# The last expert's rows are added by products with ones and zeros, and the final norm joins the experts' stage

## The diff under test

The last expert's rows are no longer scattered. The residual without them is reloaded during the last expert's products; then, for each of four tiles of 128 tokens, a 66x128 matrix of ones and zeros (token number equal to row number, `hot`) times the scaled rows (in two parts, `y_split`) is added to the reloaded rows from PSUM. `final_stage` is removed: its work for the norms and the memory products moves into `experts_stage` as `FinalWork`, behind each engine's work for the experts, with no boundary between. The memory weights are asked for two pieces earlier, the first weight blocks of `mixing_stage` when the last piece has been used. The keys' own norms and turns (`MemoryKeys`) move into "out2", where they go with its steps, and "out2" uses 6 PSUM banks where it used 8.

```diff
+def memory_keys(m, rows, keys, at):
+    k = MemoryKeys(m, "mk1", 1, rows, keys, None, (6, 7), at)
+    on_tensor = lambda pe: {12: [lambda: k.turn(pe)]}
+    on_scalar = lambda act: {2: [lambda: k.squares(act)], 9: [lambda: k.scale(act)], 16: [lambda: k.take(act)]}
+    on_vector = lambda dve: {7: [lambda: k.invert(dve)]}
+    return on_tensor, on_scalar, on_vector
...
-def experts_stage(m, at, memory, grow):
+class FinalWork:
+    def __init__(self, m, x, gained, r, hn, mem_split, mk_rows, mv, weights, grow, numbers, y_split, hot, row, junks, at,
+                 slots, used):
+        self.m, self.x, self.gained, self.r, self.hn, self.grow, self.numbers = m, x, gained, r, hn, grow, numbers
+        self.y_split, self.hot, self.row, self.junks, self.used = y_split, hot, row, junks, used
+        self.ss = m.area("fin_ss", [P, 2, 4], at)
+        names = ("cleared numbered row_ready hot_ready y_high y_low added summed taken squared act_squared gained root "
+                 "inverse variance root2 inverse2 normed turned evicted")
+        self.s = {name: m.sem("fin_" + name) for name in names.split()}
+        self.loaded = [m.sem(f"fin_loaded{t}") for t in range(4)]
+        def take(dst):
+            return lambda step, u, psum: m.nc.scalar.activation(dst[:, u, :], psum, ACT.Copy)
+        jobs = [dict(kind="tokens", act=None, split=lambda k: mem_split[:, k], tiles=TILES2[:2], engine="act",
+                     take=take(dst), early=True) for dst in (mk_rows, mv)]
+        self.g = KeptGemm(m, "mem1", jobs, slots, 4, (0, 1, 14, 15), weights)
+    def pair(self, t):
+        return 6 - 2 * (t % 2)
+    def load(self, sp):
+        m = self.m
+        sp.dma_start(self.numbers[:], m.dram["numbers"].to_broadcast([CAP, SEQ])).then_inc(self.s["numbered"], 16)
+        sp.wait_ge(m.scattered, 16 * (NE - 1))
+        for t in range(4):
+            sp.dma_start(self.x[:, t, :], m.resid[META + t * P:META + (t + 1) * P, :]).then_inc(self.loaded[t], 16)
+        sp.dma_start(self.grow[:], m.dram["final_norm_g"].unsqueeze(0).to_broadcast([P, D])).then_inc(m.grow_loaded, 16)
+    def on_tensor(self, pe):
+        m, s, ps = self.m, self.s, self.m.ps
+        def place(t):
+            if t == 0:
+                pe.wait_ge(s["hot_ready"], 1)
+                pe.wait_ge(s["y_low"], 2)
+            if t >= 2:
+                pe.wait_ge(s["summed"], t - 1)
+            for half in range(2):
+                for part in range(2):
+                    ins = pe.matmul(ps[:, self.pair(t) + half, :], self.hot[:, t * P:(t + 1) * P],
+                                    self.y_split[part][:, half * 512:(half + 1) * 512], start=part == 0, stop=part == 1)
+            ins.then_inc(s["added"], 1)
+        def turn(u):
+            t, half = divmod(u, 2)
+            pe.wait_ge(s["normed"], t + 1)
+            if u >= 2:
+                pe.wait_ge(s["evicted"], u - 1)
+            if u == 0:
+                pe.wait_ge(s["summed"], 4)
+            for k in range(4):
+                f = 4 * half + k
+                ins = pe.transpose(ps[:, 4 + u % 2, k * P:(k + 1) * P], self.x[:, t, f * P:(f + 1) * P], m.ident)
+            ins.then_inc(s["turned"], 1)
+        work = {1: [lambda: place(0), lambda: place(1)], 2: [lambda: place(2)], 4: [lambda: place(3)]}
+        for u in range(8):
+            work.setdefault(12 + u // 2, []).append(lambda u=u: turn(u))
+        self.g.products(pe, work)
+    def on_scalar(self, act):
+        m, s, g, ss, r, nc = self.m, self.s, self.g, self.ss, self.r, self.m.nc
+        n_steps = len(g.steps)
+        count = 0
+        def square(which, t, rows):
+            nonlocal count
+            nc.scalar.activation(self.junks[1][:], rows[:, t, :], ACT.Square, scale=D ** -0.5,
+                                 accum_out=ss[:, which, t:t + 1]).then_inc(s["act_squared"], 1)
+            count += 1
+            act.wait_ge(s["act_squared"], count)
+        for i in range(3):
+            g.high_of(act, i)
+        act.wait_ge(*self.used)
+        for half in range(2):
+            nc.scalar.activation(self.y_split[0][:, half * 512:(half + 1) * 512], m.ps[0:CAP, 4 + half, :], ACT.Copy,
+                                 scale=m.gates[:, NE - 1:NE]).then_inc(s["y_high"], 1)
+        for i in range(3, 8):
+            g.high_of(act, i)
+        act.wait_ge(s["cleared"], 1)
+        for t in range(4):
+            act.wait_ge(s["summed"], t + 1)
+            square(0, t, self.x)
+            if t % 2:
+                act.wait_ge(s["gained"], t)
+                square(1, t - 1, self.gained)
+            g.high_of(act, 8 + t)
+        nc.scalar.activation(r[:, 0, 0, :], ss[:, 0, :], ACT.Sqrt, bias=m.eps[:, 0:1]).then_inc(s["root"], 1)
+        act.wait_ge(s["variance"], 1)
+        nc.scalar.activation(r[:, 1, 0, :], r[:, 0, 1, :], ACT.Sqrt, bias=m.eps[:, 0:1]).then_inc(s["root2"], 1)
+        act.wait_ge(s["inverse2"], 1)
+        act.wait_ge(s["gained"], 4)
+        for t in range(4):
+            nc.scalar.activation(self.x[:, t, :], self.gained[:, t, :], ACT.Copy,
+                                 scale=r[:, 2, 0, t:t + 1]).then_inc(s["normed"], 1)
+            g.high_of(act, 12 + t)
+        for unit in g.units:
+            g.take(act, unit)
+    def on_vector(self, dve):
+        m, s, g, ss, r, nc = self.m, self.s, self.g, self.ss, self.r, self.m.nc
+        step = m.dve_steps.on(dve)
+        nc.vector.memset(ss[:], 1.0).then_inc(s["cleared"], 1)
+        nc.vector.tensor_copy(self.row[:], m.rows[:, NE - 1:NE]).then_inc(s["row_ready"], 1)
+        dve.wait_ge(s["numbered"], 16)
+        dve.wait_ge(s["row_ready"], 1)
+        nc.vector.tensor_scalar(self.hot[:], self.numbers[:], self.row[:, 0:1], None, ALU.is_equal).then_inc(s["hot_ready"], 1)
+        for i in (0, 1):
+            g.dve_low(dve, i)
+        dve.wait_ge(s["cleared"], 1)
+        for half in range(2):
+            dve.wait_ge(s["y_high"], half + 1)
+            c = slice(half * 512, (half + 1) * 512)
+            nc.vector.scalar_tensor_tensor(
+                out=self.y_split[1][:, c], in0=m.ps[0:CAP, 4 + half, :], scalar=m.gates[:, NE - 1:NE],
+                in1=self.y_split[0][:, c].bitcast(F32), op0=ALU.mult, op1=ALU.subtract).then_inc(s["y_low"], 1)
+        dve.wait_ge(m.grow_loaded, 16)
+        for t in range(4):
+            dve.wait_ge(self.loaded[t], 16)
+            dve.wait_ge(s["added"], t + 1)
+            rows = self.x[:, t, :].rearrange("p (a c) -> p a c", a=2)
+            nc.vector.tensor_tensor(rows, m.ps[:, self.pair(t):self.pair(t) + 2, :], rows, ALU.add).then_inc(s["summed"], 1)
+            dve.wait_ge(s["summed"], t + 1)
+            nc.vector.tensor_tensor(self.gained[:, t, :], self.x[:, t, :], self.grow[:], ALU.mult).then_inc(s["gained"], 1)
+            if t % 2:
+                dve.wait_ge(s["gained"], t + 1)
+                nc.vector.tensor_tensor_reduce(
+                    out=self.junks[0][:], in0=self.gained[:, t, :], in1=self.gained[:, t, :], scale=1.0 / D, scalar=0.0,
+                    op0=ALU.mult, op1=ALU.add, accum_out=ss[:, 1, t:t + 1]).then_inc(s["squared"], 1)
+                dve.wait_ge(s["squared"], t // 2 + 1)
+        dve.wait_ge(s["root"], 1)
+        step(nc.vector.reciprocal(r[:, 1, 1, :], r[:, 0, 0, :]))
+        step(nc.vector.tensor_tensor(r[:, 0, 1, :], ss[:, 1, :], r[:, 1, 1, :], ALU.mult))
+        nc.vector.tensor_tensor(r[:, 0, 1, :], r[:, 0, 1, :], r[:, 1, 1, :], ALU.mult).then_inc(s["variance"], 1)
+        dve.wait_ge(s["root2"], 1)
+        step(nc.vector.reciprocal(r[:, 2, 1, :], r[:, 1, 0, :]))
+        nc.vector.tensor_tensor(r[:, 2, 0, :], r[:, 2, 1, :], r[:, 1, 1, :], ALU.mult).then_inc(s["inverse2"], 1)
+        dve.wait_ge(*g.low_done(7))
+        dve.wait_ge(*g.low_done(1))
+        for u in range(8):
+            half = u % 2
+            dve.wait_ge(s["turned"], u + 1)
+            bank = m.ps[:, 4 + u % 2, :].rearrange("p (k c) -> p k c", k=4)
+            gain = spread(m.colrange("a_norm", KD)[:, 4 * half:4 * half + 4], P)
+            nc.vector.tensor_tensor(self.hn[:, 4 * half:4 * half + 4, (u // 2) * P:(u // 2 + 1) * P], bank, gain,
+                                    ALU.mult).then_inc(s["evicted"], 1)
+            if u in (1, 3):
+                g.dve_low(dve, 14 if u == 1 else 15)
+def experts_stage(m, at, memory, final):
...
@@ -1392,6 +1565,7 @@
     rows_in = m.area("ex_rows_in", [CAP, 1], at, U32)
     rows_out = m.area("ex_rows_out", [CAP, 1], at + 32, U32)
     gate = m.area("ex_gate", [CAP, 1], at + 64)
+    row = m.area("fin_row", [CAP, 1], at + 96)
     high_done = m.sem("ex_high_done")
     low_done = m.sem("ex_low_done")
     used = m.sem("ex_pieces_used")
@@ -1414,6 +1588,16 @@
     pool_passed = m.sem("ex_pool_waits_passed")
     quarter = lambda bank: bank[:, 0:4 * CAP].rearrange("p (k c) -> p k c", k=4)
+    at -= 5 * size
+    y_split = [m.area(f"fin_y{i}", [CAP, D], at - 12288 + 8192 * i, F32R) for i in range(2)]
```

(58 more changed lines are left out.)

## The program it belongs to

```python
def expert_choice_ffn(h, w_router, w_gate, w_up, w_down):      # h: 528 x 1024, 16 experts
    ...
        g, idx = lax.top_k(aff.T, cap)                         # cap = 66 rows for each expert
        xg = hs[idx]
        ...
        y = jnp.einsum('ecf,efd->ecd', jax.nn.silu(a) * u, w_down)
        y = y * g[..., None].astype(y.dtype)
        out = jnp.zeros((L, D), y.dtype).at[idx.reshape(-1)].add(y.reshape(-1, D))

# first_block, end
        h = h + expert_choice_ffn(...)
    y = rms_norm(h, final_norm_g)
    return y[:, N_META:, :]                                    # 512 x 1024

# second_block
    mem_n = rmsnorm(mem, mem_norm)                             # 256 x 1024
    for layer in range(DEPTH_2):                               # 2 layers
        mk, mv = memory_kv(mem_n, mem_w_kv[layer], mem_k_gain[layer])
        # layer 0: mlstm_layer, starts with rmsnorm(x, a_norm), ends with x + (...) @ w_out
        # layer 1: mla_layer, reads mk, mv of layer 1

def memory_kv(mem_n, w_kv, k_gain):
    mk, mv = split_cols(mem_n @ w_kv, [MEM_WIDTH, MEM_WIDTH])
    mk = rmsnorm(mk.reshape(bsz, nm, MEM_HEADS, MEM_HEAD_DIM), k_gain)
    return mk, mv.reshape(bsz, nm, MEM_HEADS, MEM_HEAD_DIM)
```

## Where the time went without the edit

| | us |
|---|---|
| median of 3 runs | 2412.07 (2405.59 to 2413.85) |
| the profiled execution's own time | 2414.9 |
| its span | 2413.0 |
| TensorE busy | 2252.2 (93% of the span) |
| VectorE busy | 1704.1 (71%) |
| ScalarE busy | 1405.9 (58%) |
| GpSimd busy | 298.3 (12%) |

### Profiler output for the unedited kernel

One profiled execution on the slowest core, in us unless ns is written; L12 is line 12 of the kernel. 1 busy time (PEld: TensorE's weight loads), 2 busy tenths in 40 slices (PEclk: granted clock), 3 DMA queues, 4 the chain that ended last, 5 costly groups with the idle time before them and its releaser, 6 DMA issues. The chain is left out here.

```text
span 2413.0 us, 31507 instructions
## 1 busy us (share of the span) xinstructions
PE 2252.2 (93%) x11325; PEld 1624.8 (67%) x11325; DVE 1704.1 (71%) x2206; ACT 1405.9 (58%) x1845; POOL 298.3 (12%) x141
## 2 busy tenths in 40 slices
PE   5998897899999999999999999799999987989989
PEld 5996666455555556555555565477797776877767
DVE  4426645689888998888888988645755546785654
ACT  3334445577767777677767776555455444665543
POOL 0007102011111111111111110120000000020000
PEclk9999897899999999999999999899999998999999
DMA  3232023799999999999999999512221130131200
GB/s 122 76 105 88 18 84 113 283 360 381 375 373 375 367 381 375 370 383 369 378 370 371 380 377 364 213 53 87 88 71 53 53 127 27 55 115 45 105 1 35
DMA packets 175241, 504.82 MB, mean 209 GB/s; under 512 B 12960, under 2 KB 53568, under 8 KB 175152
## 3 DMA queue, kind: packets, MB, share of 16 engines
q1 hardware_dynamic: 171568, 494.98, 55.4%
q0 software_dynamic: 3584, 8.66, 1.6%
HBM read 492.85 MB, written 10.75 MB: 209 GB/s over the span
## 5 line engine op out<-in xcount | busy, mean ns | idle before, releaser
L1566 DVE TENSOR_TENSOR pieces_low<-pieces,pieces_high 128x2048 fp32r<-128x2048 f32 x384 | 873.6, 2290 | 126.8 <-ACT pieces_high L1522 124.1
L1522 ACT ACTIVATE pieces_high<-pieces 128x2048 fp32r<-128x2048 f32 x384 | 732.8, 1916 | 267.0 <-PE ps L1453 266.7
L1453 PE MATMUL ps<-pieces_high,ex_x 128*66 128x512 f32 x2048 | 567.5, 394 | 5.1 <-DVE ex_hidden L1576 3.0
L1453 PEld LDWEIGHTS ps<-pieces_high,ex_x 128*66 128x66 f32 x2048 | 277.4, 137 | 193.3 <-issue 5.0
L536 DVE TENSOR_TENSOR in_w<-ring,in_w 128x256 fp32r<-128x256 f32 (+4 forms) x364 | 175.1, 486 | 257.4 <-ACT in_w L530 255.5
L1453 PE MATMUL ps<-pieces_low,ex_x 128*66 128x512 f32 x1024 | 319.8, 393 | 0.0
L1453 PE MATMUL ps<-pieces_high,ex_h 128*66 128x512 f32 x1024 | 290.2, 395 | 10.8 <-DVE pieces_low L1566 9.0
L530 ACT ACTIVATE in_w<-ring 128x256 fp32r<-128x256 f32 (+4 forms) x364 | 159.8, 441 | 221.3 <-PE ps L621 88.6
L1959 PE MATMUL ps<-hn_split,in_w 128*128 128x512 f32 (+1 forms) x888 | 228.6, 408 | 5.5 <-DVE hn_split L536 2.7
L1453 PEld LDWEIGHTS ps<-pieces_high,ex_h 128*66 128x66 f32 x1024 | 137.4, 137 | 109.7 <-DVE pieces_low L1566 19.8
L485 PE MATMUL ps<-out_w,out_a 128*128 128x512 f32 (+1 forms) x816 | 193.3, 399 | 13.8 <-DVE out_a L536 12.5
(11 more groups left out here) (424 smaller groups left out, 2674.9 us busy)
## 6 DMA issues: line engine op xcount, KB each, us to landing
pieces<-in_w_gate SPq DMA_DIRECT2D x128, 1024.0 KB, 7.3
pieces<-in_w_up SPq DMA_DIRECT2D x128, 1024.0 KB, 7.8
pieces<-in_w_down SPq DMA_DIRECT2D x128, 1024.0 KB, 8.5
ring<-in_a_w_in SPq DMA_DIRECT2D x24, 1024.0 KB, 5.1
ring<-in_w_in SPq DMA_DIRECT2D x12, 1024.0 KB, 4.9
ring<-in_b_w_in SPq DMA_DIRECT2D x4, 2048.0 KB, 7.9
ring<-in_a_w_out SPq DMA_DIRECT2D x2, 3072.0 KB, 11.4
ring<-in_b_w_out SPq DMA_DIRECT2D x2, 3072.0 KB, 14.3
```

Of the source, the lines that this page charges most:

```text
L1453: ins = pe.matmul(ps[0:CAP, banks + c, :], parts[a][:, k0 + k, :], w[b][:, k, c * 512:(c + 1) * 512], start=start and k == 0 and a == b == ...
L1522: nc.scalar.activation(m.high[:, n % NSPLIT, :], m.pieces[:, n % NPIECE, :], ACT.Copy).then_inc(high_done, 1)
L1566: nc.vector.tensor_tensor(m.low_part[:, n % NSPLIT, :], m.pieces[:, n % NPIECE, :], m.high[:, n % NSPLIT, :].bitcast(F32), ALU.subtract).t ...
```

## Measured

New time over old: 0.996, so close to no change.

The kernel with the change takes 2402.22 us (median of 17 runs, 2398.14 to 2406.94), the kernel before 2412.07 (17 runs, 2403.86 to 2417.31): ratio 0.996, 95% interval 0.9949 to 0.9971, some 10 us less. The profiled executions have spans of 2399.9 and 2413.0 us.

A forecast was written before the change was run, and what follows sets the result against it. The prediction took the 51.1 us seam between the last expert's final product and mixing_stage, not throughput, as the bound. Saving 15 us there and giving back 4 in "out2" nets 11: 2412 to 2401 us, range 2394 to 2408.

The forecast's parts named there:

- the four steps: Memory products left behind the norm: four steps, spaced by ScalarE's and GpSimd's splits, because the products run from 1537.6, not 1548.
- the scatter, its landing and the reload hold back the first square: Seam between the last expert's final product and mixing_stage: these three were said to delay the first square by 14 us.
- The norm: First normed tile in the seam: expected near 1558.5 instead of 1563.4, a gain of only 5 us.
- the four adds: VectorE's adds from PSUM, one per tile; with gain products and two reductions, about 1.25 us each, 12.5 us in all.
- The roots with their table load: End of the chain to the first normed tile, after VectorE's work: about 4 us.
- The part behind the norm: Rest of the seam after the first normed tile: to shrink from 25.3 us to about 15.5, with the keys gone too.
- Out2: Later stage that takes over the keys' work: ScalarE's 20.4 us idle hides most, 4 us together given back.
- The burst of the keys' squares: Squares with a table load at the third step of "out2": a cost of 1 to 2 us.
- The eight transposes: Transposes on TensorE in "out2": a cost of 1 to 2 us.
- the missing banks: Two banks fewer at the change of halves in "out2": a cost of 1 to 2 us.
- The sum: Whole kernel: 15 us saved in the seam, 4 given back in "out2", net 11 us.

## Looking back

### Why the prediction was right on the time and in part wrong on the cause

**The main cause.** The kernel is some 10 us faster (2402.2 against 2412.1) mainly because four more of the 16 steps of the memory products are done before the norm is ready, so that four and not eight stand behind it. In the traces the seam, from the end of the last expert's last product to the first split of `mixing_stage`, shrinks from 51.1 us to 37.4, and its part behind the first normed tile from 25.3 us to 15.1. Of these 10.1 us, 2.9 are the memory keys' norms and turns, which only move to "out2" and cost 2.6 there; some 7 are left for the four steps. With the splits 8 to 11 put back behind the normed tiles, and their low parts shared between VectorE and GpSimd as before, but all else as changed, that part is 26.3 us, the whole seam 47.0, and the kernel took 2408.8 us, the same as the kernel before within the noise (ratio 0.9994, interval 0.9983 to 1.0006). It needs an early start of the products as well: with the new order, but the scatter, the reload and the boundary all back, they start 10.7 us behind the last expert's product, and the kernel took 2408.1 us (ratio 0.9982, interval 0.997 to 0.9993). So the new order alone is worth some 4 us, the early start alone 1.6 us that are not clear of noise, and both together 10.

**The step that failed: "the scatter, its landing and the reload hold back the first square", and so bound the seam.** They did hold back the first square of the norm, by 14.1 us, and the change brought it to 5.2. But with the scatter and the reload put back and no boundary in front of the memory products, the first square came at 12.1 us, the seam grew by only 3.1 us, and the kernel took 2402.5 us against 2402.2. With the products of ones and zeros kept and the boundary put back, the seam grew by 2.0 us and the kernel took 2400.9. With either edit alone the memory products still start within 3 us of the last expert's product, and what the edit costs is too little for the medians to tell. With both they start 10.7 us behind it, the seam grows by 8.3 us and the kernel takes 5.9 us more. So what cost time was less that the norm waited for the scatter's round trip than that a boundary made the memory products wait for it too.

**The norm was forecast 5 us earlier, and came 3.6 earlier.** The reason given, that the four adds lengthen VectorE's chain, was right, and its size was short: from the first add to the end of the last reduction 12.5 us were forecast and 15.5 measured (1539.8 to 1555.3). The roots with their table load made up for a part of it, 2.9 us where 4 were forecast. The prices were those of VectorE working alone. Beside GpSimd's splits a reduction took 2.20 us instead of 1.22, and three of the four gain products 1.68 to 2.33 instead of 1.22; the adds, which read PSUM and one tile of SBUF, stayed at 1.22. The Trainium skill, "SBUF — State Buffer", section "SBUF: two separate sides", states that a VectorE operation with two SBUF inputs and a GpSimd operation that reads SBUF take turns, each for a whole instruction. By that rule the trace agrees: only the operations with two SBUF inputs stretched, by 0.5 to 1.1 us, and a GpSimd split takes 1.27 us alone.

**The part behind the norm was forecast to shrink from 25.3 us to 15.5, and measured 15.1.** Four steps were counted, and four it was, and 10 of the forecast 15 us of the seam were rightly put here. But the four steps were put down to the earlier start and the keys alone. The order of ScalarE's splits, which the prediction did not price, decides it as much: with the same early start and the old order the part was 26.3 us.

**"Out2" was forecast to give back 4 us; it gave back 2.6, and the stage behind it returned 1.3.** The burst of the keys' squares was forecast to cost 1 to 2 us and cost nothing: TensorE ran through it without a wait. The eight transposes cost 1.0 us and the missing banks 1.3. Unforeseen was that the next stage's root no longer loads a table (1.28 us). The Trainium skill, "ScalarE: Activation LUTs", section "What ACT_TABLE_LOAD costs", gives 1283 ns for the load and 2.66 us for a switch with its drain; here the stage's first normed tile came 1.3 us sooner, which is the load alone and not the 2.66. In the seam, too, ScalarE's root begins 1.3 us behind the end of the split before the load (1555.16 to 1556.47); the measured figure decides. With the keys put back in the seam the kernel took 2402.3 us: the medians show no worth in their move, and the traces 1.6 us.

**The sum.** Forecast 15 less 4, 11 us; by the traces 13.7 less 2.6 plus 1.3, 12.4; by the medians 9.9. The misses are small and partly cancel: the norm's 1.4 us too few against 2.7 us too many charged to "out2" and behind it. So the time says little about whether the causes were right; only taking the parts back one at a time did.

### What to carry to other kernels

When a wait is removed, ask what was queued behind it: here the work that could fill the wait brought most of the gain (2408.8 us without its new order, 2402.2 with it), and the wait's own chain little (2402.5 us with the scatter and the reload put back). Filling a wait takes both an early start and an order, with slots enough, that lets the filler run on until the awaited result is there. In these runs a stage boundary cost little by itself (2400.9 us) and more when one engine had a transfer under way (2408.1 us).

### What was unexpected of the hardware

- VectorE's operations of two SBUF inputs took 2.2 us instead of 1.22 beside GpSimd's splits, and one of only 4 columns 1.20 us instead of 0.16, while a reciprocal of 4 columns, with one input, stayed at 0.18: the small operation waited for nearly a whole split of the other engine (1.27 us alone).
- A stage boundary behind an indirect scatter opened 6.9 to 7.0 us after the scatter's issue, although the profile has GpSimd busy with it for 1.5 us. With nothing under way, engines were past it within 0.3 us of the last product.
- When TensorE had been idle for 8.9 us, the granted clock stayed at 0.50 (1.2 GHz) for some 12 us behind the hole, until about 1570, and six products took 2.93 us instead of 1.64. So the hole cost again after it had ended.
- In two of the late stages' windows of 15 us the granted clock was 0.89 in one execution and 1.00 in the trace of a nearly equal kernel, in the same work. In all, the late stages differed by 3.3 us, as much as a whole edit in the seam.
